# Fifteen table and row loads issued from GpSimd's queue instead of SyncE's, and one early activation on ScalarE

**Profile.** How to read it: one execution, slowest core, us unless ns; L and a number is a source line. 1 busy time by engine, 2 the same in 40 slices (tenths; PEclk the granted TensorE clock), 3 DMA queues, 4 the chain that set the end, 5 groups by cost and what they waited for, 6 DMA issues and landing times.

```text
span 2764.9 us, 35362 instructions
## 1 busy us (share of the span) xinstructions
PE 2722.8 (98%) x12523; PEld 2212.9 (80%) x12523; DVE 1551.2 (56%) x2553; ACT 1260.9 (46%) x2380; POOL 20.9 (1%) x19
## 2 busy tenths in 40 slices
PE   8999999999999999999999999999999999999998
PEld 7778877888888888888788888888888887888876
DVE  5877756654545455555555554545455554565655
ACT  5552245544444444444555544444444444444433
POOL 0000000000000000000000000000000000000000
PEclk9999999999999999999999999999999999999999
DMA  6552223556565655556555556565655555555564
GB/s 208 174 161 84 62 92 107 185 177 193 176 190 179 190 181 187 188 184 222 160 167 183 194 174 195 176 193 177 190 179 191 184 187 156 167 170 167 176 229 153
DMA packets 251873, 477.48 MB, mean 173 GB/s; under 512 B 19496, under 2 KB 23536, under 8 KB 251120
## 3 DMA queue, kind: packets, MB, share of 16 engines
q1 hardware_dynamic: 247104, 468.82, 54.2%
q10 hardware_dynamic: 4656, 7.15, 0.7%
HBM read 473.82 MB, written 2.10 MB: 172 GB/s over the span
## 4 chain that ended last, share of the span: by engine, by line
PE 92%; DVE 5%; ACT 1%; issue 1%; DMA 0%; SPq 0%; ACTq 0%; POOL 0%; DVEq 0%
PE ps L1045 28%; PE ps L1047 28%; PE ps L1046 28%; PE ps L828 2%; DVE gs L1261 1%; DVE w_lo L1535 1%; PE ps L1108 1%; PE ps L1107 1%; PE ps L1098 1%; ACT w_hi L730 0%; DMA raw<-in_even_w_in 0%; DVE gs L1259 0%; PE ps L1187 0%; PE ps L1031 0%; PE ps L1030 0%
## 5 line engine op out<-in xcount | busy, mean ns | idle before, releaser
L1535 DVE TENSOR_TENSOR w_lo<-raw,w_hi 128x512 fp32r<-128x512 f32 (+1 forms) x1776 | 1157.0, 686 | 786.4 <-ACT w_hi L730 782.2
L730 ACT CAST w_hi<-raw 128x512 fp32r<-128x512 f32 (+1 forms) x1776 | 1030.6, 620 | 760.4 <-PE ps L1047 647.5
L1045 PE MATMUL ps<-w_hi,xh 128*128 128x512 f32 (+1 forms) x2464 | 987.1, 401 | 8.4 <-DVE w_lo L1535 7.2
L1046 PE MATMUL ps<-w_lo,xh 128*128 128x512 f32 (+1 forms) x2464 | 972.8, 395 | 0.0
L1047 PE MATMUL ps<-w_hi,xl 128*128 128x512 f32 (+1 forms) x2464 | 972.8, 395 | 0.0
L1045 PEld LDWEIGHTS ps<-w_hi,xh 128*128 128x128 f32 x2464 | 464.9, 189 | 120.5 <-DVE w_lo L1535 13.0
L1047 PEld LDWEIGHTS ps<-w_hi,xl 128*128 128x128 f32 x2464 | 464.5, 189 | 110.5
L1046 PEld LDWEIGHTS ps<-w_lo,xh 128*128 128x128 f32 x2464 | 465.0, 189 | 103.6
L1045 PE MATMUL ps<-w_hi,fh 128*128 128x512 f32 x1056 | 422.3, 400 | 5.5 <-DVE w_lo L1535 5.5
L1047 PE MATMUL ps<-w_hi,fl 128*128 128x512 f32 x1056 | 418.9, 397 | 0.0
L1046 PE MATMUL ps<-w_lo,fh 128*128 128x512 f32 x1056 | 418.6, 396 | 0.0
(11 more groups left out here) (277 smaller groups left out, 1102.4 us busy)
## 6 DMA issues: line engine op xcount, KB each, us to landing
raw<-in_ffn_w_gate SPq DMA_DIRECT2D x176, 512.0 KB, 4.5
raw<-in_ffn_w_up SPq DMA_DIRECT2D x176, 512.0 KB, 4.5
raw<-in_ffn_w_down SPq DMA_DIRECT2D x176, 512.0 KB, 4.3
raw<-in_w_in SPq DMA_DIRECT2D x112, 512.0 KB, 3.8
raw<-in_even_w_in SPq DMA_DIRECT2D x80, 512.0 KB, 3.6
raw<-in_odd_w_in SPq DMA_DIRECT2D x64, 512.0 KB, 4.4
raw<-in_even_w_out SPq DMA_DIRECT2D x32, 512.0 KB, 3.7
raw<-in_odd_w_out SPq DMA_DIRECT2D x32, 512.0 KB, 4.7
```

The costliest lines, as they stand in the source:

```text
L730: act.copy(w_tile(w_hi, w2_hi, blk, k), raw[:, slot, kk, 0:blk.width]).then_inc(hi_ready, 1)
L1045: pe.matmul(acc(blk, t), hi_x[:, blk.kt0 + k, tok], hi_w, start=(k == 0), stop=False)
L1046: pe.matmul(acc(blk, t), hi_x[:, blk.kt0 + k, tok], lo_w, start=False, stop=False)
L1535: TT(w_tile(w_lo, w2_lo, blk, k), raw[:, slot, kk, 0:w], w_tile(w_hi, w2_hi, blk, k).bitcast(F32), ALU.subtract).then_inc(lo_ready, 1)
```

**Starting point.**

| | us |
|---|---|
| median of 3 runs | 2764.93 (2762.75 to 2765.56) |
| the profiled execution's own time | 2766.73 |
| its span | 2764.9 |
| TensorE busy (PE) | 2722.8 (98%) |
| VectorE busy (DVE) | 1551.2 (56%) |
| ScalarE busy (ACT) | 1260.9 (46%) |
| GpSimd busy (POOL) | 20.9 (1%) |
| share of PE in the chain that ended last | 92% |

**Reference program.**

```python
def rms_norm(x, g):
    return x * lax.rsqrt(jnp.mean(x * x, axis=-1, keepdims=True) + EPS) * g

def even_mixer(hn, w_in, conv_w, a_log, dt_bias, sinks, onorm, w_out):
    proj = hn @ w_in                      # 256 x 2048 @ 2048 x 5392
    qa, ka, va, qkv_b, z, beta_raw, a_raw = jnp.split(proj, EVEN_SPLITS, axis=-1)
    ...

for i in range(DEPTH):                    # DEPTH = 2
    mixer = even_mixer if i % 2 == 0 else odd_mixer
    h = h + mixer(rms_norm(h, ...), ...)
    h = h + (silu(hn @ w_gate) * (hn @ w_up)) @ w_down
```

**Patch.** The 15 loads leave SyncE's queue. GpSimd issues 13 of them (eight of rows, five of small vectors) once the last quarter of x has landed, and the two tables (256 KB of constants, 448 KB of masks) once TensorE has done the 16 steps of the first block. TensorE no longer waits for the constants in `turn_rows`; VectorE waits for them at the first use of `upper` instead. ScalarE runs a one-column Square before it waits for its first operand.

```diff
@@ block.sync
-            def load_rows():
-                sp.dma_start(consts[:, P:C_LEVEL], a["consts"][:, P:C_LEVEL]).then_inc(rest_loaded, 16)
-                ...
-                sp.dma_start(masks[:, :, :], ...).then_inc(masks_loaded, 16)
@@ load(blk, ...)
                     if blk.b == 0 and gi < 4:
                         load_x(gi)
-                    if blk.b == 0 and gi == 4:
-                        load_rows()
@@ block.scalar
+            act.wait_ge(pool_init, 1)
+            act.activation(l2_q_r[:, 0, 0:1], neg_half[:, 0:1], ACT.Square)
             act.wait_ge(cols_ready, 1)
@@ block.tensor, turn_rows
                 n = N_ROWS_A - 16
-                pe.wait_ge(rest_loaded, 16)
                 pe.wait_ge(rows_loaded, 16 * len(ROWS_A))
@@ block.vector, during
                 if blk is by["z"][0] and k == 5:
                     dve.wait_ge(g_ready, 1)
+                    dve.wait_ge(rest_loaded, 16)
@@ block.gpsimd
+            def load_rows():
+
+                for name, n in ROWS_A[1:]:
+                    ...
+                    gp.dma_start(hb[at:at + n, 0, 0:P], src.rearrange(pattern, **kw)).then_inc(rows_loaded, 16)
+                gp.dma_start(hb[0:N_ROWS_B, 1, 0:P],
+                             a["even_conv"].rearrange("a t (k c) -> (a t k) c", c=P)).then_inc(rows_loaded, 16)
+                for dst, src, n in ((dt_bias, a["even_dt_bias"], 8), (a_log, a["even_a_log"], 8),
+                                    (sinks, a["even_sinks"], 16), (onorm, a["even_onorm"], P), (b_f, a["b_f_2"], 8)):
+                    gp.dma_start(dst, src.to_broadcast([P, n])).then_inc(small_loaded, 16)
+                gp.wait_ge(mm_done, KT)
+                gp.dma_start(consts[:, P:C_LEVEL], a["consts"][:, P:C_LEVEL]).then_inc(rest_loaded, 16)
+                gp.dma_start(masks[:, :, :], ...).then_inc(masks_loaded, 16)
+
+            gp.wait_ge(x_loaded[3], 16)
+            load_rows()
             inverse_root(rstd[:, 0, :], ms, 2, ms_ready, 1, rstd_ready)
```

More of the change, by code:

```diff
@@ L1725, in inverse_root @@
                 gp.tensor_tensor(dst, src, neg_half[:, 0:n], ALU.pow).then_inc(done, 1)
+            def load_rows():
+                for name, n in ROWS_A[1:]:
+                    src = {"ffn0_norm": a["ffn_norm"][0:1], "ffn1_norm": a["ffn_norm"][1:2],
+                           "odd_norm": a["odd_norm"], "final_norm": a["final_norm"], "pool_scale": a["pool_scale_2"],
+                           "conv2": a["conv_w_2"], "b_s": a["odd_b_s"]}[name]
+                    pattern = {"final_norm": "(k c) -> k c", "conv2": "a t (k c) -> (a t k) c",
+                               "b_s": "a k c -> (a k) c"}.get(name, "a (k c) -> (a k) c")
+                    kw = {} if name == "b_s" else {"c": P}
+                    at = COL[name] - COL["ffn0_norm"]
+                    gp.dma_start(hb[at:at + n, 0, 0:P], src.rearrange(pattern, **kw)).then_inc(rows_loaded, 16)
[6 more added lines that the diff above has]
+                gp.dma_start(consts[:, P:C_LEVEL], a["consts"][:, P:C_LEVEL]).then_inc(rest_loaded, 16)
+                gp.dma_start(masks[:, :, :], a["consts"][:, C_LEVEL:N_CONST].rearrange("p (l c) -> p l c", l=LEVELS)
+                             ).then_inc(masks_loaded, 16)
+            gp.wait_ge(x_loaded[3], 16)
+            load_rows()
             inverse_root(rstd[:, 0, :], ms, 2, ms_ready, 1, rstd_ready)
```

**After the run.** The kernel needs nearly the same time, 0.16% less.

| | before | after |
|---|---|---|
| median, us | 2765.48 (2761.83 to 2767.39, 17 runs) | 2759.74 (2758.01 to 2762.82, 17 runs) |
| the profiled execution's own time, us | 2766.73 | 2760.72 |
| its span, us | 2764.9 | 2758.9 |
| TensorE busy, us | 2722.8 | 2719.4 |
| rows turned (start of the 88x88 transpose), us | 36.05 | 31.08 |

The ratio is 0.9984, with a 95% interval of 0.9978 to 0.9991: 2.5 to 6.1 us less, 4.4 in the middle (0.0016 x 2765). The two medians lie 5.7 us apart, inside that interval.

A forecast was written before the change was run, and what follows sets the result against it. The prediction took TensorE to bound the kernel nearly throughout, starved once at the start. Stall 2.76 plus clock 1.6 gave 4.4 us, 2764.9 - 4.4 = 2760.5; it predicted 2760.4 us, range 2757.5 to 2765.0.

The forecast's parts named there:

- near 10.5: Start of the kernel: with SyncE's queue free, the fifth weight load goes out near 10.5 us, before TensorE asks at 18.7.
- The size, 4.4 us: Start of the kernel, block 0: stall and lower clock both come back, 2.76 + 1.6 = 4.4 us, and the end moves as much.
- 1.6 us of lower clock: Last 48 products of block 0: 7.6 us at granted clock 0.50, 6.0 at full clock, so 1.6 us goes to the clock.
- SyncE's queue held up by the issues: Start: SyncE issues the moved loads from 8.02 to 14.89 us, then the fifth weight load; TensorE stands still for 2.76 us.
- worth next to nothing: Before block 0: the 1.28 us table load leaves ScalarE's path, but TensorE must first turn x's second quarter, 8.08 to 10.05.
- TensorE is bound by its own work from there on: After block 0's stall is gone: TensorE waits for nothing more, so the end moves by the full 4.4 us.
- a small burden: Block 1: the tables now move while it streams, 704 KB, counted as a small burden.
- The way to the other side: Row loads: 3 us per GpSimd issue, rows land at 40 us, TensorE stands 8 us, time 2770; slower by over 0.2%: 0.11.

**Why the prediction was right, and where its steps were off.**

The kernel's time fell because one stall at the start went away. Before, SyncE issued 15 small and middle-sized loads from 8.02 to 14.89 us, and only then the fifth weight load, at 14.89; ScalarE got to it at 20.40, TensorE stood still for 2.76 us and then ran for some 3 us at a granted clock of 0.50, 1.2 GHz instead of 2.4. Its next 48 products took 7.61 us. After the change the fifth load left at 9.15 us (forecast: near 10.5), ScalarE took it at 14.70, TensorE did not stall there, and the same 48 products took 6.08. The two terms are 2.76 + 1.53 = 4.29 us of the 4.97 by which the changed kernel is ahead when it turns the rows, and of the 4.4 us (2.5 to 6.1) that the ratio of 0.9984 makes of the whole time.

- **The size, 4.4 us, and the time of 2760.4.** It was forecast as 2.76 us of stall and 1.6 us of lower clock; 2.76 and 1.53 came back. Measured: 2759.74. That the whole comes so near is partly luck: the forecast had left out a new stall that cost 1.08 us and gains of 1.76 us ahead of the old one (both below), which offset each other to 0.68, and the interval of 2.5 to 6.1 us would not have told 4.4 from 5.0.
- **The cause, SyncE's queue held up by the issues.** Right, but only half told. Experiments put either part of the loads back in its old place on SyncE. With the two tables there (704 KB, two issues) the fifth weight load left at 9.49 us, but ScalarE got to it only 7.4 us later. With the 13 small loads there (13 issues) it left at 13.98, only 0.9 us sooner than before, and ScalarE got to it 4.3 us later instead of 5.5. Neither stalled block 0, and the kernels took 2760.6 and 2760.7 us. Both came close to a stall: TensorE was slower in its first 48 products there than in the changed kernel (8.79 and 9.55 us against 7.88), and at the changed kernel's pace I estimate stalls of 0.5 and 1.4 us in place of none. So issue time and traffic both made the stall, the parts don't add, and of the two groups the 13 small issues let the load arrive later (18.28 against 16.88 us). How much of the 2.76 us belongs to each is not shown. The Trainium skill says ("DMA: Bandwidth & Descriptors", section "Issuing engines are not separate DMA queues") that DMAs issued from several engines share the same DMA engines, and that using several saves only the time to issue them. The traces agree: the fifth load's issue came free of the 6.9 us of other issues, and the traffic still met on the DMA engines.
- **The function table, "worth next to nothing".** Nothing of it shows in the times: the early activation alone, added to the kernel before, gave a ratio of 1.0005 (0.9996 to 1.0015), as the stall behind it stayed (2.28 us); the changed kernel without it took 2759.11 us. The reason given, that TensorE's second turn of x always covers the table load, was too strong: without the early activation block 0 waited 0.38 us for VectorE and started at 10.51 us, with it at 9.04 (0.58 us of this is x itself, which was turned later), and it turned the rows 2.1 us later. What that is worth at the end stays open, below the spread of the runs.
- **"TensorE is bound by its own work from there on" failed.** A new stall of 0.81 us came in block 1, and cost 1.08 us by the turned rows. The prediction had weighed the tables, and called them a small burden; with the tables moved a block later the stall stayed (1.98 us). It was the five broadcast vectors: GpSimd's queue, in which they stood, moved 0.13 MB from 17 to 24 us for 26.9% of the DMA engines' time, while SyncE's queue of weights moved 1.09 MB; with the vectors issued from 33 us on GpSimd's queue took 3.0% there, the weights moved 1.97 MB, and the stall was gone. The Trainium skill says ("DMA: Bandwidth & Descriptors", section "Queues, rings and completion order") that a DMA engine takes turns between the queues packet by packet, which fits a queue of few bytes taking a quarter of the engines' time. It is not the whole account. The same shares give some 0.18 us of an engine for each of the 146 packets that went with the vectors, and 0.03 us for each of the other 105 of GpSimd's queue (estimates, from 16 engines times 7 us); and the two queues' shares in the changed kernel add up to 82.1%, so the engines were idle in part while a weight load issued at 17.93 us was out until 25.3. Why the broadcasts cost so much is open.
- **Not forecast: 0.96 us of earlier start and 0.80 us in the first 48 products.** They more than made up for the new stall. Over the eight traces TensorE turned the second quarter of x from 7.51 to 8.44 us on and the first product began between 8.99 and 10.51, so the start differs as much between kernels as this gain is large. That part was not isolated, and is not claimed for the change.
- **The way to the other side, 3 us for each issue on GpSimd, did not happen.** Its 13 issues ran from 12.94 to 19.78 us, 0.53 us each, and the last row load, issued at 16.57, took 3.9 us to land, 10 us before TensorE turned the rows.

**What to carry to other kernels.**

When a queue issues loads in order, look at which load the busiest engine waits for, and at what stands ahead of it both as issues and as bytes; taking away one of the two may be enough, and then the second gave nothing more here that the times could show. Moving small loads to another engine's queue frees the first queue but not the DMA engines: broadcasts of 32 to 512 bytes to each of 128 partitions cost the big loads in flight here far more than their size, so issue them when no prefetch has to catch up. Add what a lower clock behind a stall takes: after the 2.76 us here about half the stall again. Not every stall brings one: behind those of 0.81 and 1.98 us in block 1 the granted clock stayed at 1.00, and 0.27 us was lost in each beyond the stall that the trace names (8.08 and 9.25 us up to the turned rows, against 7.00).

**What the runs showed of the hardware.**

- An issue on GpSimd took 0.49 to 0.71 us, one on SyncE 0.29 to 0.93; GpSimd's were not the slow ones that the prediction feared.
- Before, the first products of block 0 started 0.23 us apart up to about 11.3 us, and 0.13 us apart afterwards; the changed kernel had 0.13 from 9.37 on. The granted clock in the stretch's row is 1.00 in both, so that column did not show this slow start:

```profile
10.00:11.00 1.00, 1.00 (x5) 1.00 (x5) 1.00 (x4) 1.00 (x4) 0.00 (x0) 1.00 1.14 385
```

```profile
10.00:11.00 1.00, 1.00 (x11) 1.00 (x10) 1.00 (x4) 0.15 (x1) 0.00 (x0) 1.00 1.10 398
```

The first is the kernel before, with 5 products in the microsecond, the second the changed kernel, with 11. TensorE stood idle for 0.94 us between the first two turns of x before, and for 0.25 us after; in the kernel with the small loads back on SyncE it was 0.97 us, and the slow products lasted to about 13 us. The idle time alone does not decide it: with the tables back on SyncE it was 0.22 us, and the products were 0.23 us apart up to about 11.5 us. What sets the slow start is open.
- ScalarE's function table took 1.28 us to load in all the traces, wherever it stood.
